# A hybrid decoder layer on one core: expert results added to x2 by products with the slots' selection matrix

**Profile.** The page is one execution under the profiler, slowest core; times in us unless marked ns, Lnnn a source line. Parts: engine busy times, 40 slices in busy tenths (PEclk is TensorE's granted clock), DMA queues, the critical chain, the costliest instruction groups (busy, mean ns, idle before and its releaser), DMA issues. The chain is left out here.

```text
span 2429.4 us, 24673 instructions
## 1 busy us (share of the span) xinstructions
PE 2024.9 (83%) x9310; PEld 1250.2 (51%) x9310; DVE 581.8 (24%) x1035; ACT 518.8 (21%) x890; POOL 221.0 (9%) x203
## 2 busy tenths in 40 slices
PE   5999998999979898876999498777887777777774
PEld 4888885777757685765877233222222222222221
DVE  4212122233355574642221300000000000000000
ACT  4222222343333433333222111000000000000000
POOL 0000000000012232240000000000000000000000
PEclk8999999999989898988999599889999889999998
DMA  5343331333332021054531899999999999999993
GB/s 208 106 135 113 115 121 53 112 115 107 90 113 96 30 66 52 9 147 141 175 106 38 348 377 413 413 416 414 411 413 408 387 394 393 400 388 400 411 409 147
DMA packets 146139, 558.10 MB, mean 230 GB/s; under 512 B 22980, under 2 KB 47655, under 8 KB 93735
## 3 DMA queue, kind: packets, MB, share of 16 engines
q1 hardware_dynamic: 128342, 508.07, 53.7%
q0 software_dynamic: 17744, 49.32, 6.6%
HBM read 526.90 MB, written 63.96 MB: 243 GB/s over the span
## 5 line engine op out<-in xcount | busy, mean ns | idle before, releaser
L2033 PE MATMUL ps<-e_raw,x 128*64 128x512 f32 x2016 | 507.7, 656 | 172.3 <-DMA e_raw<-in_w 171.0
L2033 PEld LDWEIGHTS ps<-e_raw,x 128*64 128x64 f32 x2016 | 149.1, 150 | 517.8 <-issue 273.9
L2042 PE MATMUL ps<-e_raw,e_hT 128*64 128x512 f32 x1008 | 225.6, 597 | 23.5 <-DMA e_raw<-in_w 22.7
L432 PE MATMUL ps<-hT_hi,w_hi 128*128 128x512 f32 x512 | 200.6, 392 | 6.8 <-DVE w_lo L409 6.8
L433 PE MATMUL ps<-hT_lo,w_hi 128*128 128x512 f32 x512 | 200.4, 391 | 0.0
L434 PE MATMUL ps<-hT_hi,w_lo 128*128 128x512 f32 x512 | 200.2, 391 | 0.0
L179 PE MATMUL ps<-hT_hi,f_hi 128*128 128x512 f32 x384 | 158.6, 413 | 2.7 <-PEq L88 2.7
L1987 DVE SCALAR_TENSOR_TENSOR e_hid<-ps,e_mid_r,e_act 128x512 f32<-128x512 f32 x16 | 12.0, 751 | 602.8 <-PE ps L2033 602.8
L2042 PEld LDWEIGHTS ps<-e_raw,e_hT 128*64 128x64 f32 x1008 | 69.0, 137 | 168.9 <-issue 121.1
L180 PE MATMUL ps<-hT_lo,f_hi 128*128 128x512 f32 x384 | 153.1, 399 | 0.0
L181 PE MATMUL ps<-hT_hi,f_lo 128*128 128x512 f32 x384 | 153.0, 398 | 0.0
(11 more groups left out here) (325 smaller groups left out, 2431.4 us busy)
## 6 DMA issues: line engine op xcount, KB each, us to landing
e_raw<-in_w SPq DMA_DIRECT2D x378, 1024.0 KB, 19.5
w_raw<-in_w_in SPq DMA_DIRECT2D x32, 1024.0 KB, 5.1
f_raw<-in_w_in SPq DMA_DIRECT2D x48, 512.0 KB, 3.9
o_raw<-in_w_o SPq DMA_DIRECT2D x16, 1024.0 KB, 5.6
proj_scratch<-p_stage POOLq DMA_DIRECT2D x8, 1024.0 KB, 8.8
s_qkv<-proj_scratch SPq DMA_DIRECT2D x8, 768.0 KB, 6.0
proj_scratch<-f_stage SPq DMA_DIRECT2D x12, 512.0 KB, 4.8
d_raw<-proj_scratch SPq DMA_DIRECT2D x8, 768.0 KB, 7.5
```

What stands on the lines that cost most here:

```text
L432: nc.tensor.matmul(out, hi[:, ch % 2, k, w], hT_hi[:, kt, :], start=kt == 0, stop=False)
L2033: mm = nc.tensor.matmul(ps[HALF[u], bank, :], xT[:, k, HALF[u]], w[:, u, j * FE:(j + 1) * FE], start=k == 0, stop=k == KT - 1)
L2042: mm = nc.tensor.matmul(ps[HALF[u], YB + c, :], hT[:, k, HALF[u]], w[:, u, c * FE:(c + 1) * FE], start=k == 0, stop=k == KC - 1)
```

**Old kernel.**

- median of 3 runs: 2434.7 us (2432.59 to 2443.4)
- the profiled execution's own time: 2431.04 us
- its span: 2429.4 us
- TensorE busy: 2024.9 us, 83%
- VectorE busy: 581.8 us, 24%
- ScalarE busy: 518.8 us, 21%
- moved by DMA: 558.10 MB
- e_raw weight loads: 378 of 1024 KB

**Task.**

```python
def reference(x, ...):
    h = rms_norm(x, norm1_w[l])
    x = x + hybrid_mixer(h, w_in[l], ...)          # 512 x 2048
    h = rms_norm(x, norm2_w[l])
    x = x + hierarchical_moe(h, w_group[l], ..., w1[l], w3[l], w2[l])
    return x

def hierarchical_moe(...):
    # top-1 group, then top-2 experts in it: each of the 512 tokens goes to 2 of 32 experts
    ...
    def expert_block(args):
        xb, e = args
        hid = jax.nn.silu(xb @ w1[e]) * (xb @ w3[e])    # 2048 -> 512
        return hid @ w2[e]                              # 512 -> 2048
    ...
    y_assign = y_slots[dest] * sorted_gate[:, None]
    y = jnp.zeros((n_tok, d_), h.dtype).at[sorted_tok].add(y_assign)
```

**Patch.** After the last down step of a pair, ScalarE writes the gated result as fp32r (y_hi) and VectorE the rest, product minus y_hi, as fp32r (y_lo). VectorE compares the slots' token numbers with a row of all token numbers, which makes selT (128 slots by 512 tokens, ones and zeros). During the next pair TensorE multiplies selT with both parts, one token tile of 128 after each of the weight steps 0 to 3 (4 tiles, 4 banks, 2 products of 128x512 each), and VectorE adds the four banks to x2. Those banks are the ones the down steps write, so the next tile and the hidden transposes wait for the addition; the table moves to bank 7. After the last pair the four tiles follow alone, and each tile of x2 is stored to the output once added. The scatters and the early store of the output are gone, x2 stays on chip, so the gathered rows and their transpose have tensors of their own, and one of the three extra preloaded weight steps is dropped (E_PRE); y_hi and y_lo lie in a preloaded step's place.

```diff
--- before.py
+++ after.py
@@ -59,7 +59,7 @@
...
 E_STEPS = 12
-E_PRE = 3
+E_PRE = 2
...
@@ -1386,8 +1386,10 @@
...
+        self.xg = sb("e_xg", [P, D])
...
@@ -1454,7 +1456,6 @@
...
                 pool.dma_start(io.x2.rearrange("(t p) d -> p t d", p=P)[:, :, cols], x2[:, :, cols]).then_inc(r.x2_stored, 16)
-                pool.dma_start(io.out.rearrange("(t p) d -> p t d", p=P)[:, :, cols], x2[:, :, cols]).then_inc(r.out_stored, 16)
         @block.scalar
         def _(act):
@@ -1571,6 +1572,7 @@
...
     for u in range(2):
         half = slice(u * SLOTS, (u + 1) * SLOTS)
+        nc.vector.tensor_copy(r.next_t[half, :], bank[half, 3 * u:3 * u + 1])
...
@@ -1650,11 +1652,12 @@
...
             pool.memset(tab_pos[:, PAD_CODE, :], -1.0).then_inc(init, 1)
+            pool.memset(r.xg[:], 0.0).then_inc(xg_zeroed, 1)
+            pool.wait_ge(xg_zeroed, 1)
             pool.wait_ge(r.x2_stored, 16 * NT)
-            pool.wait_ge(r.out_stored, 16 * NT)
...
             pool.sem_inc(go, 1)
...
@@ -1837,11 +1841,10 @@
...
-        y, xg = spare[:, 0, :], spare[:, 1, :]
...
+        xg = r.xg
+        xT = sb("e_xT", [P, KT, P])
+        tok_row, selT = sb("e_tok_row", [P, T]), sb("e_selT", [P, T], F32R)
...
@@ -1851,12 +1854,14 @@
...
         G, U, YB, XB = 0, 1, 2, 6
-        HB, TB = 2, 3
+        HB, TB = 2, 7
         XR = KT // 4
+        LAST = ((YB, YB + 2), (XB, G))
...
@@ -1894,38 +1899,28 @@
             with sp.Fori(1, full) as i:
...
             pair(full, False, True)
+            for t in range(NT):
+                sp.wait_ge(added, full * NT + (NT + t + 1))
+                sp.sem_inc(sp_go, 1)
+                sp.dma_start(io.out[t * P:(t + 1) * P, :], x2[:, t, :]).then_inc(stored, 16)
+            sp.wait_ge(stored, NT * 16)
         @block.gpsimd
         def _(pool):
...
-            for u in range(2):
-                pool.iota(row_i[u][:], [[0, 1]], base=int(BIG), channel_multiplier=0, **fl).then_inc(init, 1)
...
+            pool.iota(tok_row[:], [[1, T]], base=-int(BIG), channel_multiplier=0,
+                      allow_small_or_imprecise_dtypes=True).then_inc(init, 1)
...
                 pool.sem_inc(go, 1)
...
                                         bounds_check=T - 1, oob_is_err=False).then_inc(rows_in, 16)
-            def pair(i, final):
-                if not final:
-                    pool.wait_ge(xt_mm, i * XR + XR)
-                    gather(i + 1)
-                pool.wait_ge(y_done, i * 2 + (2 + AHEAD))
-                for u in range(2):
-                    pool.sem_inc(go, 1)
-                    pool.indirect_dma_start(out=io.out, out_offset=bass.IndirectOffsetOnAxis(
-                        ap=row_i[u][:, 0:1], axis=0), in_=y, in_offset=None, bounds_check=T - 1,
-                        oob_is_err=False, compute_op=ALU.add).then_inc(scattered, 16)
-                    pool.wait_ge(scattered, i * 32 + (16 * u + 16))
-                pool.sem_inc(y_free, 1)
...
             with pool.Fori(0, full) as i:
-                pair(i, False)
-            pair(full, True)
+                pool.wait_ge(xt_mm, i * XR + XR)
+                gather(i + 1)
         @block.scalar
         def _(act):
@@ -1948,10 +1942,10 @@
                 if not final:
                     for q in range(XR):
                         x_out(i + 1, q)
-                act.wait_ge(moved, i + 1)
                 act.wait_ge(used[DOWN_END], i * 2 + 2)
-                nc.scalar.activation(y[:, 0:D // 2], ps[:, YB:YB + 2, :].rearrange("p c n -> p (c n)"), ACT.Copy,
-                                     scale=gate[:, 0:1]).then_inc(y_done, 1)
+                for c in range(4):
+                    nc.scalar.activation(y_hi[:, c * 512:(c + 1) * 512], ps[:, YB + c, :], ACT.Copy,
+                                         scale=mid_g[:, 0:1]).then_inc(hi_done, 1)
...
             with act.Fori(0, full) as i:
@@ -1970,18 +1964,41 @@
...
-            def pair(i, final):
...
+            def add(k, t):
+                dve.wait_ge(sum_mm, k * NT + (t + 1))
+                nc.vector.tensor_tensor(x2[:, t, :], ps[:, YB:YB + 4, :].rearrange("p c n -> p (c n)"), x2[:, t, :],
+                                        ALU.add).then_inc(added, 1)
+            def last_add(k, t):
+                dve.wait_ge(sum_mm, k * NT + (t + 1))
+                for h in range(2):
+                    at = x2[:, t, h * (D // 2):(h + 1) * (D // 2)]
+                    ins = nc.vector.tensor_tensor(at, ps[:, LAST[t % 2][h]:LAST[t % 2][h] + 2, :].rearrange("p c n -> p (c n)"), at,
+                                                  ALU.add)
+                ins.then_inc(added, 1)
+            def pair(i, first, final):
                 dve.wait_ge(slot_done, i + 1)
-                nc.vector.tensor_copy(mid_i[:], r.next_i[:])
+                if not first:
...
+                    dve.wait_ge(lo_done, i * 4)
+                nc.vector.tensor_copy(mid_t[:], r.next_t[:])
...
                 if not final:
                     select(i + 1)
+                if not first:
+                    add(i, 0)
+                if not final:
...
                     slots_of(nc, dve, r, ps[:, TB, :], i + 2)
+                if not first:
+                    for t in range(1, NT):
+                        add(i, t)
...
@@ -1989,19 +2006,22 @@
...
                 dve.wait_ge(mid_done, i + 1)
-                dve.wait_ge(y_free, i + AHEAD)
-                for u in range(2):
-                    nc.vector.tensor_copy(row_i[u][HALF[u], :], mid_i[HALF[u], :])
-                nc.vector.tensor_copy(gate[:], mid_g[:]).then_inc(moved, 1)
-                dve.wait_ge(moved, i + 1)
-                dve.wait_ge(used[DOWN_END], i * 2 + 2)
-                nc.vector.tensor_scalar(y[:, D // 2:], ps[:, YB + 2:YB + 4, :].rearrange("p c n -> p (c n)"), gate[:, 0:1],
-                                        None, ALU.mult).then_inc(y_done, 1)
+                nc.vector.tensor_scalar(selT[:], tok_row[:], mid_t[:, 0:1], None, ALU.is_equal).then_inc(selt_done, 1)
+                for c in range(4):
+                    dve.wait_ge(hi_done, i * 4 + (c + 1))
+                    part = slice(c * 512, (c + 1) * 512)
+                    nc.vector.scalar_tensor_tensor(out=y_lo[:, part], in0=ps[:, YB + c, :], scalar=mid_g[:, 0:1],
+                                                   in1=y_hi[:, part].bitcast(F32), op0=ALU.mult,
+                                                   op1=ALU.subtract).then_inc(lo_done, 1)
...
-            with dve.Fori(0, full) as i:
-                pair(i, False)
-            pair(full, True)
+            pair(0, True, False)
+            with dve.Fori(1, full) as i:
+                pair(i, False, False)
+            pair(full, False, True)
+            for t in range(NT):
+                last_add(full + 1, t)
         @block.tensor
         def _(pe):
@@ -2049,21 +2069,37 @@
...
                 transpose_x(q)
...
+            def sums(k, t, banks):
+                if t == 0:
+                    pe.wait_ge(selt_done, k)
+                    pe.wait_ge(lo_done, k * 4)
+                for c in range(4):
+                    out, part = ps[:, banks[c], :], slice(c * 512, (c + 1) * 512)
+                    nc.tensor.matmul(out, selT[:, t * P:(t + 1) * P], y_hi[:, part], start=True, stop=False)
+                    mm = nc.tensor.matmul(out, selT[:, t * P:(t + 1) * P], y_lo[:, part], start=False, stop=True)
+                mm.then_inc(sum_mm, 1)
             def pair(i, first, final):
...
                 up_or_gate(i, 0, G, first)
-                pe.wait_ge(y_done, i * 2 + AHEAD)
                 if not final:
                     table(i + 1)
-                for d in range(1, 4):
-                    up_or_gate(i, d, G, first)
-                for d in range(4, 8):
-                    up_or_gate(i, d, U, first)
+                for d in range(1, 8):
+                    if not first and d <= NT:
+                        if d > 1:
+                            pe.wait_ge(added, i * NT + (d - 1))
+                        sums(i, d - 1, range(YB, YB + 4))
+                    up_or_gate(i, d, G if d < 4 else U, first)
                 if not final:
...
                     for q in range(2):
...
                 pe.wait_ge(hid_done, i + 1)
+                if not first:
+                    pe.wait_ge(added, i * NT + NT)
                 for j in range(KC):
...
@@ -2081,6 +2117,10 @@
             with pe.Fori(1, full) as i:
...
             pair(full, False, True)
+            for t in range(NT):
+                if t >= 2:
+                    pe.wait_ge(added, full * NT + (NT + t - 1))
+                sums(full + 1, t, [LAST[t % 2][c // 2] + c % 2 for c in range(4)])
 def program(nc, io):
@@ -2111,10 +2151,13 @@
...
+            pre_at = nc.sbuf_base
             e_pre = back.enter_context(nc.sbuf_tensor("e_pre", [P, E_PRE, 2, KC * FE], F32))
```

(89 more changed lines are left out.)

**Forecast.** Transfers, mainly expert weights, were taken as the limit. Fifteen pairs at 3 us less, minus 5 for prefetch, about 8 for stalls and 5 for the tail, gave net 27 to 30 us less: 2405 us, range 2385 to 2433.

**After the run.** Faster: a run takes 2.4% less time than it did.

The kernel with the change takes 2376.8 us (median of 4 runs, 2374.63 to 2378.68), against 2434.9 us before in the same comparison: a ratio of 0.9763, 95% interval 0.9748 to 0.9778. The profiled execution spans 2374.0 us (before 2429.4).

What follows compares the result with a forecast made beforehand.

Steps and rivals of the forecast that it cites:

- The stage is bound by transfers, and their relief shortens it: Expert stage, 1616 to 2403 us: weight queue 92.4% and software queue 6.1% of the engines; a pair falls from 65.6 to 62.5 us.
- The scatters cost 2.7 us a pair in their own packets, about 3 in all, 45 us in the stage: Expert pairs: of the software queue's 4.0 us a pair, 2.7 are the adding scatters; removal saves 3 us in each of fifteen pairs.
- 32 products at 0.392 us are 12.5 us a pair: TensorE in each expert pair: the added fp32r products of 128x512 take 0.392 us each, 12.5 us together.
- TensorE needs 60 to 61 us a pair: Expert pairs: TensorE's 47.7 us plus 12.5 of added products gives 60 to 61 us, just under the transfers.
- Near-equal limits give back 8 us: Expert stage: small stalls, with TensorE and transfers almost equally long, take back about 8 us of the gain.
- One step less loaded ahead costs 5 us: Weight prefetch of the expert stage: one prefetched step less costs one step of transfer, about 5 us.
- The tail grows by 5 us: After the last weight product: 22.6 us becomes about 28, from parts 3.6, products 12.5, last addition 2.3, store and close 9.
- The strongest way to slower, TensorE at 66 us a pair: Expert pairs: shared-bank stalls put 5 us on TensorE's 61, giving about 2448 us; chance of slower by over 0.5%: 0.09.

**Why the direction was right and the size wrong.**

The main cause of the 58 us is the removal of the adding scatters from a stage that is bound by DMA. With only the scatters left out of the kernel before, the time fell from 2432.5 to 2355.8 us and the weight stream of the expert stage (from its first weight product to the end of its last) by 59.7 us; the rest of that fall is a tail of 4.6 us instead of 22.6, which the changed kernel does not get, as its own tail takes 22.9. With the scatters put back into the changed kernel it took 2439.8 us, no faster than before. Nearly half of the scatters' cost is the adding: with plain writes of the same rows the kernel took 2398.5 us and the stream 28.8 us less than before.

Point by point:

- *The stage is bound by transfers, and their relief shortens it.* Right. TensorE waited 155 us of 730 in the stage for weights before and not at all after.
- *The scatters cost 2.7 us a pair in their own packets, about 3 in all, 45 us in the stage.* This is the step of the prediction that failed most: it measured 59.7 us, 4.0 over each of fifteen pairs, with pairs of 65.5 us on the mean before and 61.4 without scatters (62.5 was forecast). Their packets are about right: the software queue's share fell from 6.5% to 2.2% of the sixteen engines, 4.3% of 65.6 us or 2.8 us a pair. What was sized too low, at 0.3 us, is what they do to the other transfers. A weight packet took 16 x 93.7% x 614 us / 32414 = 0.284 us beside them and 0.280 without, which is 0.9 us over a pair's 3456 packets. Together that is 3.7 us a pair, about 56 us in fifteen pairs; the last 4 us are not traced further. The "DMA: Bandwidth & Descriptors" page of the Trainium skill, in its rules for kernel authors, says that an accumulating DMA reads its destination and writes it later; the trace fits this in that such a scatter landed after 12.2 us and a plain one after 9.4.
- *32 products at 0.392 us are 12.5 us a pair.* Wrong in the price. The 0.392 us is the mean length of one product in the table of groups, and the lengths of neighbouring products overlap. The rate is in the stretch from 200 to 300 us of the kernel before, which the prediction cited for its clock: TensorE busy throughout with 443 products in 100 us, 0.226 us each. In the changed kernel a token tile of eight took 2.07 us at the full clock. The "TensorE: Matmul & The Clock Gate" page of the Trainium skill, in the section "Back-to-back issue gap", gives N / 2.4 + 2.5 ns for the gap of a single product at the full clock, which is 216 ns for 512 columns, and about 131 ns for a sustained stream of weight loads and products. The trace is close to the first, at 0.23 us from product to product, though each had its own weight load; the second does not hold for these.
- *TensorE needs 60 to 61 us a pair.* Right in sum (61.4) by luck, as two errors cancel: 47.7 + 9.8 + 3.95 is 61.4. The products took 9.8 us, not 12.5: three tiles at 2.07 and the first one at 3.6. Not foreseen was a stall of 3.95 us: VectorE makes the four low parts and then the selection, for which the table products wait. After that idle time the granted clock was 0.50, the lower level of 1.2 GHz, at which the table took 1.87 us instead of 1.06 and the first tile 0.43 us a product.
- *Near-equal limits give back 8 us.* Too much. With the table's products moved behind the next weight step the stall went away, but the kernel gained only 4.6 us in the stream (2372.2 against 2376.8 us in all), since the transfers, at 60.9 or 62.1 us a pair, took over.
- *One step less loaded ahead costs 5 us.* Wrong. In the kernel without scatters, two steps instead of three changed 2355.8 to 2356.8 us. The transfers had idled a quarter of the stretch from 1425 to 1440 us with the ring full, and the extra step fell there.
- *The tail grows by 5 us.* Wrong: it is 22.9 us against 22.6. The four tiles of products took 10 us, the first addition began while they ran, and the last store closed 6.8 us after the last addition.
- *The strongest way to slower, TensorE at 66 us a pair.* It did not happen. The additions, 2.3 us each, lie under weight products, and TensorE waited for none of them; its only long wait is the stall of 3.95 us. (By its own terms that sum is about 2451 us, not 2448: 0.4 us in fifteen pairs and twice 5 on 2434.7.)

The sum redone with the measured sizes: 59.7 for the scatters, minus 0.8 for the prefetch, minus 4.6 for TensorE's own limit, minus 0.2 for the tail, gives 54 where the prediction had 45 - 5 - 8 - 5 = 27. So 15 of the 27 us that it missed are the scatters, and 12 are three costs that were set too high. The two spans differ by 55.4, of which 1.3 is an earlier start of the stage, whose cause no run isolates; the medians differ by 58.

**What to carry to other kernels.**

In a stage where the DMA engines are never idle, price a scatter by taking it out, not by its queue's share: it slowed its neighbours too, and here an adding one cost about twice a plain one of the same rows. Work given to TensorE there is nearly free up to the transfer time of the stage (9.8 us of products a pair and the stall beside them cost 4.6 us in sixteen pairs), and a short lead of loaded steps can carry it over pairs whose transfers take a little longer. Take the price of a product from how many start in a fully busy stretch, never from its mean duration, and put products that wait for a slow side chain behind one more step of real work.

**What the runs showed of the hardware.**

- The full transfer rate of this stage was 422 GB/s, steady, without scatters; beside two adding scatters a pair it was 402, beside plain ones 417.
- An adding scatter of one item's rows kept GpSimd busy for 1.57 us on the mean, a plain one for 0.99 us.
- The count of bytes written to device memory cannot be read as what scatters send: it rose by 33.5 MB, the size of all their 128-row tiles, for scatters that sent 8.4 MB, the rest of the rows being dropped by the bounds check.
- fp32r products of 128x512 with a 128x128 weight load before each ran one every 0.23 us at the full clock and every 0.43 us at the lower level, which TensorE had after idling 3.95 us (granted clock 0.50); by the next token tile it was back at the full one.
